# Back-to-back input pieces at the head, and vector and scalar work moved in engine order, in a four-layer decoder trunk

## The diff under test

Four things are changed. (1) At the head, pieces two to four of x are issued right behind the first, where they waited for piece one or for half of the first weight tile; weight tiles two and three now wait for pieces three and four, where both waited for piece two. (2) The scaled spatial weights of group g+1 are made after the second unit of group g, where they were made at the start of their own group. (3) The reciprocal roots of the two blocks of a pass are made at two hooks one unit apart, where both were made at the first. (4) In the last output projection the add into the sum of squares is put behind the next block's add into x.

```diff
-        input_x(1, after=(("x", 0, 0),))
-        input_x(2, after=(("w", head[0], 0),))
-        input_x(3, after=(("x", 0, 1),))
-        head.append(load_wtile(1, split=True, after=(("x", 0, 2),)))
-        head.append(load_wtile(2, split=True, after=(("x", 0, 3),)))
+        for q in range(1, 4):
+            input_x(q)
+        head.append(load_wtile(1, split=True, after=xk(0, 2 * PC, PC)))
+        head.append(load_wtile(2, split=True, after=xk(0, 3 * PC, PC)))
...
-            unit = 0
-            for jp in range(8):
-                s = load_wtile(base + 4 + jp)
-                W = wbuf[s].rearrange("p (a m k c) -> p a m k c", a=2, m=2, k=KD)
-                g = jp
+            def make_wb(g):
                 wb = wsTs[g % 2]
                 ws_g = wsb[:, g * 128:(g + 1) * 128]
                 P.add("dve", lambda e, wb=wb, ws_g=ws_g: e.tensor_tensor(
                     out=wb, in0=ws_g.unsqueeze(1).broadcast_to([128, NTC, 128]),
                     in1=rstdv[:, :].unsqueeze(2).broadcast_to([128, NTC, 128]), op=ALU.mult),
                     reads=(("wsTm",), ("rstdv",)), writes=(("wx", g % 2),))
+
+            unit = 0
+            make_wb(0)
+            for jp in range(8):
+                s = load_wtile(base + 4 + jp)
+                W = wbuf[s].rearrange("p (a m k c) -> p a m k c", a=2, m=2, k=KD)
+                g = jp
+                wb = wsTs[g % 2]
...
+                        if jj == 0 and tb == 1 and g < 7:
+                            make_wb(g + 1)
...
-                    place = (0, 2) if l % 2 == 0 else ("b", 0, 0)
-                    hooks[place] = [lambda o=o: [make_rstd(o * T + tb * TB, TB) for tb in range(NTB)]]
+                    for tb in range(NTB):
+                        place = (0, 2 + tb) if l % 2 == 0 else ("b", 0, tb)
+                        hooks[place] = [lambda o=o, tb=tb: make_rstd(o * T + tb * TB, TB)]
...
-        def sum_sq(t0, n, k):
+        def sum_sq(t0, n, k, late=None):
...
+            def add_up():
+                P.add("dve", lambda e: e.tensor_tensor(out=acc[a][:, o:o + n].bitcast(F32R), in0=acc[a][:, o:o + n], in1=sq[i][:, 0:n], op=ALU.add),
+                      reads=ks + (("sq", i),), writes=ks)
+
+            if late is None:
+                add_up()
+            else:
+                late.append(add_up)
...
-        def out_block(s, dd, dmc, p, t0, n, square=True):
+        def out_block(s, dd, dmc, p, t0, n, late=None, square=True):
...
+            while late:
+                late.pop(0)()
             if square:
-                sum_sq(g0, n, dmc)
+                sum_sq(g0, n, dmc, late)
```

More of the change, by code:

```diff
@@ L259, in sum_sq @@
             ks = acck(a, o, n)
-            P.add("dve", lambda e: e.tensor_tensor(out=acc[a][:, o:o + n].bitcast(F32R), in0=acc[a][:, o:o + n], in1=sq[i][:, 0:n], op=ALU.add),
-                  reads=ks + (("sq", i),), writes=ks)
+            def add_up():
[5 more added lines that the diff above has]
+                late.append(add_up)
         def rs_keys(t0, n):
@@ L359, in out_proj_last @@
                         k = 2 * dp + dd
-                        out_block(slots[dp], dd, k, p, t0, n, square=not final)
-                        while late:
-                            late.pop(0)()
+                        out_block(slots[dp], dd, k, p, t0, n, late, square=not final)
                         if final:
```

## The computation

```python
def rmsnorm(x, g):
    return x * rsqrt(mean(x * x, axis=-1) + EPS) * g

def mixer_a(h, w_in, v_norm_g, w_s, b_s, w_out):      # layers 0 and 2
    u, v, z = split(h @ w_in, 3, axis=-1)             # each (b, 2048, 2048)
    v = rmsnorm(v, v_norm_g)                          # in chunks of 128 positions
    ws = tril(w_s)                                    # 8 groups, 128 x 128
    mixed = einsum("gts,bnsgc->bntgc", ws, v) + b_s
    return (u * mixed * silu(z)) @ w_out

def mixer_b(h, w_in, w_conv, w_out):                  # layers 1 and 3
    bg, cg, xs, z = split(h @ w_in, 4, axis=-1)
    conv = causal_conv3(cg * xs, w_conv)
    return (bg * conv * silu(z)) @ w_out

for i in range(4):                                    # x: (8, 2048, 1024) float32
    x = x + mixer(rmsnorm(x, norm_g[i]))
return rmsnorm(x, final_g)
```

## Where the time went without the edit

| | |
|---|---|
| median of 3 runs | 2088.14 us (2088.05 to 2165.94) |
| profiled execution, its own time | 2087.99 us |
| span of its slowest core | 2086.4 us (cores 2082.2 to 2086.4) |
| TensorE busy | 2043.3 us (98%) |
| VectorE busy | 1043.6 us (50%) |
| ScalarE busy | 638.2 us (31%) |
| TensorE's share of the chain that ended last | 95% |
| DMA, mean | 82 GB/s |

### Its profile

The page is one execution under the profiler, slowest core; times in us unless marked ns, Lnnn a source line. Parts: engine busy times, 40 slices in busy tenths (PEclk is TensorE's granted clock), DMA queues, the critical chain, the costliest instruction groups (busy, mean ns, idle before and its releaser), DMA issues.

```text
span 2086.4 us, 27878 instructions; the slowest of 8 cores (2082.2 to 2086.4 us)
## 1 busy us (share of the span) xinstructions
PE 2043.3 (98%) x9914; PEld 950.1 (46%) x9914; DVE 1043.6 (50%) x1520; ACT 638.2 (31%) x1382; POOL 84.7 (4%) x164
## 2 busy tenths in 40 slices
PE   5999999999999999999999999999999999999997
PEld 2444444444444444444444444444444444444445
DVE  3176504664554555555614663166545556465545
ACT  3522163113333214333163114511133332333222
POOL 0000000000000000000000000000000000000000
PEclk9999999999999999999999999999999999999999
DMA  7743444344344443443344344343443444355442
GB/s 154 172 80 63 70 72 82 66 96 79 69 76 81 81 72 70 81 81 70 73 81 79 63 81 74 69 82 61 81 79 70 74 81 81 66 117 121 81 82 82
DMA packets 40488, 171.82 MB, mean 82 GB/s; under 512 B 3104, under 2 KB 19616, under 8 KB 23712
## 3 DMA queue, kind: packets, MB, share of 16 engines
q0 software_dynamic: 23040, 151.01, 40.6%
q1 hardware_dynamic: 17312, 19.03, 2.9%
HBM read 312.63 MB, written 8.39 MB: 154 GB/s over the span
## 4 chain that ended last, share of the span: by engine, by line
PE 95%; DMA 1%; ACT 1%; DVE 1%; issue 1%; DVEq 0%; ACTq 0%; SPq 0%; POOLq 0%
PE bank L487 42%; PE bank L327 21%; PE bank L448 20%; PE bank L407 10%; PE bank L453 1%; DMA x_sb<-x 1%; DMA wslot<-wt 1%; ACT rstd L268 0%; ACT L268 0%; DVE wx L433 0%; DVE tm L461 0%; DVE x_sb L318 0%; DVE acc L260 0%; ACT rstd L270 0%; PE bank L277 0%
## 5 line engine op out<-in xcount | busy, mean ns | idle before, releaser
L487 PE MATMUL bank<-hT,wslot 128*128 128x512 bf16 x4096 | 886.7, 379 | 4.9 <-ACT tm L494 4.4
L487 PEld LDWEIGHTS bank<-hT,wslot 128*128 128x128 bf16 x4096 | 399.9, 98 | 490.1 <-issue 9.6
L448 PE MATMUL bank<-hT,wslot 128*128 128x512 bf16 x2048 | 464.6, 380 | 0.0
L327 PE MATMUL bank<-y_sb,wslot 128*128 128x512 bf16 (+1 forms) x2080 | 432.3, 370 | 0.0
L327 PEld LDWEIGHTS bank<-y_sb,wslot 128*128 128x128 bf16 x2080 | 203.6, 98 | 225.1
L448 PEld LDWEIGHTS bank<-hT,wslot 128*128 128x128 bf16 x2048 | 195.5, 98 | 213.9 <-issue 2.5
L407 PE MATMUL bank<-wslot,hT 128*128 128x512 bf16 x1024 | 228.1, 385 | 2.1 <-DVE hT L311 1.8
L496 DVE TENSOR_TENSOR wx<-bank,tm 128x512 f32<-128x512 f32 x128 | 88.5, 692 | 246.7 <-PE bank L487 208.0
L456 ACT ACTIVATE tsz<-bank 128x512 f32<-128x512 f32 x128 | 76.4, 597 | 371.4 <-PE bank L448 371.3
L257 ACT ACTIVATE sq<-x_sb 128x512 f32<-128x512 f32 (+1 forms) x126 | 77.7, 617 | 307.0 <-DVE x_sb L329 307.0
L494 ACT ACTIVATE tm<-bank 128x512 f32<-128x512 f32 x128 | 76.3, 596 | 311.4 <-PE bank L487 311.4
(11 more groups left out here) (48 smaller groups left out, 857.4 us busy)
## 6 DMA issues: line engine op xcount, KB each, us to landing
wslot<-wt POOLq DMA_DIRECT2D x127, 1024.0 KB, 9.2
wslot<-wt POOLq DMA_DIRECT2D x32, 512.0 KB, 8.5
x_sb<-x SPq DMA_DIRECT2D x8, 1024.0 KB, 14.9
out<-x_sb SPq DMA_DIRECT2D x9, 512.0 KB, 3.0
out<-x_sb SPq DMA_DIRECT2D x14, 256.0 KB, 2.4
wsb_sb<-wsb SPq DMA_DIRECT2D x2, 1024.0 KB, 9.4
v_sb<-wt POOLq DMA_DIRECT2D x1, 1024.0 KB, 16.2
cst_sb<-cst SPq DMA_DIRECT2D x1, 148.0 KB, 9.1
```

What stands on the lines that cost most here:

```text
L327: P.add("pe", lambda e, k=k: e.matmul(banks[b][:, 0:n], lhsT=W[:, dd, k, :], rhs=y_sb[:, k, t0:t0 + n], start=(k == 0), stop=(k == KI - 1) ...
L448: P.add("pe", lambda e, bk=bk, W=W, jj=jj, m=m, k=k, t0=t0: e.matmul(banks[bk][:, :], lhsT=W[:, jj, m, k, :], rhs=hT[:, k, t0:t0 + TB], st ...
L487: P.add("pe", lambda e, bk=bk, W=W, m=m, k=k, t0=t0: e.matmul(banks[bk][:, :], lhsT=W[:, m, k, :], rhs=hT[:, k, t0:t0 + TB], start=(k == 0 ...
```

## A guess before measuring

The prediction took TensorE, busy 98% of the span, as the bound, so only its gaps could be won: 7.7 + 3.5 + 3 = 14 us off 2088.1 gives 2074 us, range 2067 to 2081.

## Measured

Run time went down by 1.3%.

The changed kernel takes 2061.53 us against 2089.23 us for the kernel before in the same series, a ratio of 0.9869 with a 95% interval of 0.9847 to 0.9891. Each median is of four runs, one of which was in the chip's slower state (2165.94 and 2492.72 us); without these two the medians are 2088.14 and 2061.48 us, 26.7 us apart. The span of the slowest core fell from 2086.4 to 2059.9 us, by 26.5 us.

The account below looks back on a forecast made before the run.

Parts of the forecast that it names:

- the head: Start of the kernel, waits for x pieces: 5.7 us plus about 2 us gained, 7.7 us in the sum.
- the postponed adds: Adds into the sum of squares in the last output projection: forecast 0, together with the tail.
- the scaled weights: Spatial products' six waits for scaled weights: made a unit early, nearly all of 4.6 us goes, say 3.5.
- the split roots: Start of each mixer B pass: roots over two units, 4.4 us of waits mostly gone, say 3.
- piece four comes at about 25 us: Head: piece four of x lands at about 25 us instead of 33, by the order of transfers.
- the third: Head: the sum that can't start before the matmuls of 26.88 us are done, at 28.8 us.
- the 5.7 forecast: Head: gain from the sum starting at 28.8 us, where TensorE restarted at 34.5 us.
- The last 2 us of the forecast: Head: about 2 us more, since TensorE need not restart at half rate after idling.
- The way to a slower kernel: B passes and head: second function-table loads and a crowded-out first weight tile make new waits exceed old, 2092 us.

## Afterwards

### Why the prediction was wrong: right mechanisms, two terms too small and one left out

The forecast was a gain of 14 us in three terms: 7.7 us at the head, 3.5 us for spatial weights scaled a unit earlier, 3 us for reciprocal roots split over two units, and nothing for the postponed adds. The kernel gained 27.7 us by its median, 26.5 us by the span of its slowest core. **The main cause is that four separate stalls of TensorE were shortened or removed, and that a stall cost more than the wait that the profile books for it: 16.8 us of the gain are waits, 9.3 us are time in which TensorE was busy for longer with the same matmuls, at the 1.2 GHz level behind the longer waits (some 5.6 us) and in small delays that no wait shows.** The steps that failed are the two terms for the scaled weights (3.5 us for 9.2) and the split roots (3 us for 5.2), which were cut below the table's waits where they should have gone above them, and the 0 for the postponed adds (4.6 us). Undoing one part at a time gave back 6.2 us (later weight tiles), 7.7 us (early scaled weights), 4.9 us (postponed adds) and 4.6 us (split roots), 23.4 us together; undoing the back-to-back issue of x gave back nothing. By stages in the traces the same parts are 7.6, 9.2, 4.6 and 5.2 us, 26.6 us together. The difference between the two sums is mostly the head, whose length varies between cores and executions: over the eight cores the first unit of mixer A began at 78.2 to 80.4 us in the changed kernel and at 84.1 to 88.1 us in the kernel before, 6.1 us apart on average.

**The head: right in kind, 7.7 us forecast, 7.6 us between the slowest cores, 6.2 us by the run that undid it.** The forecast said that the DMA engines are full there, that the order of the transfers decides, that piece four comes at about 25 us, and that TensorE's own order caps the gain at a fourth sum ("the third" in its words) from about 28.8 us. The piece had landed by 25.82 us. The sum started at 29.47 us, where it had started at 34.49, which is 5.0 us of the 5.7 forecast; what capped it was ScalarE, whose squares of piece four stood behind the roots of piece three until 28.28 us, and TensorE idled 0.44 us for them. With weight tiles two and three put back to waiting for piece two, and x still issued back to back, piece four landed at 32.0 us and the kernel took 2067.7 us. With x chained as before and the tiles deferred it took 2061.1 us. So of the two edits only the one that takes two weight tiles (2.1 MB) out of x's way acts; the forecast did not tell them apart. The Trainium skill, page "DMA: Bandwidth & Descriptors", section "Queues, rings and completion order", says that each DMA engine takes packets in turn from the queues that have work. By that rule early weight tiles slow x down however early x was issued, and these two runs agree (piece four usable at 32.0 us beside them, no longer waited for at 27.1 us without them). The last 2 us of the forecast were for a restart at the lower clock level, and that came true with 2.6 us: the fourth sum took 1.03 us instead of 1.86, and the matmuls behind it to the end of the v products 50.1 us instead of 51.9. The granted clock was 0.50 from 36.1 to 39.8 us in the kernel before and 1.00 from 30.4 to 34.0 us in the changed kernel. That 5.0 and 2.6 add up to almost the 7.7 forecast is in part luck.

**The scaled weights: right in kind, 3.5 us forecast, 9.2 us by stages and 7.7 us by the run that undid them.** This is the term that failed most. The forecast took the 4.6 us of the table of waits as its upper bound and cut it. The table has only the idle time. In the first pass of mixer A the background squares fill VectorE between the units, and the scaling of a group's weights stood behind them. Timeline of the kernel before:

```profile
119.73 0.69 DVE L260 TENSOR_TENSOR acc<-acc,sq 128x512 fp32r<-128x512 f32 x1
...
120.33 1.22 DVE L433 TENSOR_TENSOR wx<-wsb_sb,rstdv 128x1024 bf16<-128x1024 f32 x1
121.47 0.69 DVE L458 TENSOR_TENSOR tsz<-bank,tsz 128x512 f32<-128x512 f32 x1
...
121.70 0.38 PE L453 MATMUL bank<-wx,v_sb 128*128 128x128 bf16 x4 [0.53 <-DVE wx L433]
```

In the kernel after, the scaling for the group that starts at 124.69 us runs from 119.96 us, two units before that group's first spatial matmuls at 127.98 us, and these wait for nothing:

```profile
119.96 1.22 DVE L436 TENSOR_TENSOR wx<-wsb_sb,rstdv 128x1024 bf16<-128x1024 f32 x1
...
127.98 0.39 PE L464 MATMUL bank<-wx,v_sb 128*128 128x128 bf16 x4
```

Besides four such waits of 0.53 us there was one of 2.14 us, at 185.4 us, where ScalarE's reciprocal roots and two table loads had pushed VectorE back. The stretch behind it, 185.67 to 191.00 us, first in the kernel before and then in the kernel after (length, TensorE busy and its matmuls, granted clock, DMA share, GB/s):

```profile
185.67:191.00 5.33, 5.33 (x22) 0.68 0.50 105
```

```profile
185.67:191.00 5.33, 5.33 (x29) 1.00 0.79 137
```

TensorE is busy for all 5.33 us in both, but gets 22 matmuls done in one and 29 in the other. The clock was at the 1.2 GHz level for part of the stretch: the granted clock was 1.00 from 180.0 to 185.4 us, wait included, 0.75 from 185.6 to 187.6, 0.50 from 187.6 to 189.6 and 0.85 from there to 191.0. The 16 matmuls of the unit took 5.18 us instead of 3.45. The Trainium skill, page "TensorE: Matmul & The Clock Gate", section "Wait — 56ns, not 53.3ns?", gives 426.7 ns from one 512-column matmul to the next at the lower level and 215.7 ns at the upper; the weight loads of this unit, 0.43 us apart in its middle, agree, and so do 16 matmuls in 3.45 us (216 ns each).

A third share is in small delays, 2.9 us of the 9.2. In the chain of the kernel before, the four spatial matmuls behind each wait of 0.53 us took 0.38 us, where those of the other units took 0.22. And in the passes that hardly wait at all the first four of a group took 0.31 us, as here, at the end of one group and the start of the next:

```profile
1124.65 0.22 PE bank L453 x4
1124.87 3.45 PE bank L448 x16
1128.33 0.31 PE bank L453 x4
```

In the kernel after they take 0.22 us in every unit. 0.09 us times 7 groups is the 0.6 us that each of these passes gained, and the kernel with the weights scaled at the start of their group lost it again (118.25 us). The timeline of the kernel before shows the same place:

```profile
1126.89 1.22 DVE L433 TENSOR_TENSOR wx<-wsb_sb,rstdv 128x1024 bf16<-128x1024 f32 x1
1128.22 0.24 PEld L453 LDWEIGHTS bank<-wx,v_sb 128*128 128x128 bf16 x4 [0.39 <-issue]
1128.26 0.38 PE L453 MATMUL bank<-wx,v_sb 128*128 128x128 bf16 x4
```

The scaling ends at 1128.11 us. The weight loads of TensorE, which otherwise start 0.22 us ahead of these matmuls, stood still for 0.39 us and started 0.11 us behind the scaling, and the matmuls came 0.1 us late. So the scaled weights did come too late there, by too little for the table, since the matmuls of the group before were still running.

**The split roots: right in kind, 3 us forecast, 5.2 us by stages and 4.6 us by the run that undid them.** ScalarE makes the roots with two instructions of 0.70 and 0.63 us for each block, behind a table load of 1.28 us. With both blocks in a row TensorE waited 1.1 us for ScalarE's copy in each pass of mixer B. The forecast booked two thirds of that 4.4 us and gave no reason for the rest; its way to a slower kernel feared the second table load. The split did add eight table loads, and TensorE's 4.4 us of waits went to zero all the same, with a further 0.2 us a pass (the 16 matmuls behind each wait had taken 3.61 us instead of 3.45, at a granted clock of 1.00). Discounting was the error: the second pair of table loads falls into a unit of 6.9 us in which ScalarE has the time.

**The postponed adds: forecast 0, measured 4.6 us by stages and 4.9 us by the run that undid them.** The forecast put them and the tail at nothing without a reason, though the table of waits had a row for it (5.3 us, the longest 4.3, for a square of the last block). In each block of 256 positions the add into the sum of squares waited on VectorE for ScalarE's square of the same block, and the next add into x stood behind it. A block took VectorE 2.70 us, while TensorE needs 1.76 us for it, so VectorE fell behind over the four blocks that also scale outputs, and the first sum of the last 256 positions waited. With the order turned a block takes VectorE 1.99 us. TensorE's wait there is 1.5 us instead of 4.3, and the next 16 matmuls take 1.76 us at full clock (the kernel before: 3.09 us for the same number, granted clock 0.56). That is 2.8 us of wait and 1.3 us of slower matmuls.

**The way to a slower kernel** that the forecast named was new table loads and a crowded first weight tile. The eight loads came and cost TensorE nothing. The second half of the first weight tile was waited for 1.0 us instead of 0.3, hidden behind the wait for piece two, as forecast.

### What to carry to other kernels

When the busiest engine is TensorE at 98%, price a wait by the stage's length and not by the table of waits: compare a unit with the wait to the same unit without it, a few units later, and count the matmuls behind it at the lower clock level; here the stages gave 9.2 us where the table gave 4.6. Read every row of that table, and for each ask which instruction stands in front of the awaited one on its own engine; moving that one, not making it faster, was the whole of three of the four gains. Where the DMA engines are full, hold back what is needed later; here issuing x earlier brought nothing beside that (2061.1 us without it, 2061.5 with it).

### What the runs showed of the hardware

TensorE's granted clock fell after a wait of only 2.14 us, in a pass in which TensorE was busy for 97% of the time: the 16 matmuls behind it took 5.18 us instead of 3.45 us, with 0.68 as the mean clock of the stretch, and again 5.15 us when the scaled weights were put back to their old place. Waits of 0.53 us (four times), 1.1 us (at the start of the passes of mixer B) and 1.5 us (in the last projection of the changed kernel) left it at the full level, 1.00 in the 2 to 3.7 us behind each. After the 4.3 us wait in the last projection (adds in their old place) the clock was 0.50 for 4.0 us. Why the clock fell after the one wait and not after the others was not tried. And an operand that comes too late for the weight load ahead of a matmul, but before the matmuls in front have ended, costs without a wait in the table: 0.09 us at the start of each group's spatial matmuls.
